# Feed-forward weights of a hybrid decoder layer loaded as 2 MB transfers, two neighbouring ring slots at a time

## The chip, the cores and the metric

The kernel runs on all eight cores of one Trainium2 chip. Each core computes 64 of the 512 tokens (with a few rows of its predecessor for the causal convolutions) and streams every weight of the layer from memory; nothing is exchanged between cores. The metric is the device time of the slowest core, in microseconds.

## The reference

The layer is a mixer and a gated MLP, each followed by a layer norm over `alpha * x + sublayer(x)`. The change lies in the second part:

```python
def conv_ffn(x, w_gate_up, ffn_conv_w, w_down):      # x (1, 512, 2048)
    gu = causal_dwconv(jnp.einsum('bsd,df->bsf', x, w_gate_up), ffn_conv_w)   # 3 taps, 2 * 5632 wide
    g, u = gu[..., :FFN_DIM], gu[..., FFN_DIM:]
    return jnp.einsum('bsf,fd->bsd', jax.nn.silu(g) * u, w_down)              # 5632 -> 2048

x = layer_norm(DEEPNORM_ALPHA * x + mix, ln1_g[l], ln1_b[l])
x = layer_norm(DEEPNORM_ALPHA * x + conv_ffn(x, w_gate_up[l], ffn_conv_w[l], w_down[l]), ln2_g[l], ln2_b[l])
```

Ahead of it, the mixer makes one input projection, latent attention with rotary positions for eight heads, a short gated convolution, and one output projection (`w_out`). All weights are float32.

## The kernel before

**Stages and ring.** The weights are cut into stages of 128 partitions x 2048 float32, 1 MB each, 8 KB in one run per partition. Stages go by number `s`: 8 for inputs and the key/value projection (`S_KV`), 4 for `w_q`, 24 for `w_mix`, 3 for `w_uq`, 16 for `w_out`, and from `S_FFN` on 132 for the feed-forward part (`S_END` is the end). `place(s)` adds the places of two matrices (`w_uk`, `w_uv`) that are loaded into the same ring and used as they are. The ring `raw` has `RAW` = 12 slots. From place `MORE_FROM` on, when the mixer's buffers are free (semaphore `ov_done`), two slots more (`raw_more`) join it, `RING` = 14. `slot_at(p)` gives the slot of place `p`, `laps_at(p)` how often that slot has been filled, `previous_in_slot(p)` whose data it held before.

**Splitting.** Float32 products are made from two parts. ScalarE rounds a stage to float32r (`high_of_piece`, L391, `wh`), VectorE subtracts that from the stage (`low_of_piece`, L396, `wl`). TensorE multiplies: 12 matmuls of 512 columns in a gate/up stage (L536), 8 in a down stage (L833). `wh` and `wl` hold `SPLIT` = 4 stages. The raw slot is free once its `wl` is made (semaphore `split_lo`).

**Queue of transfers.** All weight transfers are issued by SyncE (SP), in the order of the stages, from one queue. `load(s, source)` waits in `wait_free(place(s))` until the slot's previous stage has been split, then issues one transfer (L479) whose end raises `raw_landed[slot]`. ScalarE waits for that in `high_of_piece`, through `landed(s, n)`.

**Order of the feed-forward part.** There are 11 chunks of 512 columns of gate and up: 8 gate/up stages for a chunk, then 4 down stages of the chunk before; the downs of the last 4 chunks (16 stages) come at the end. The last five stages (`LATE`) are split in quarters, but for the very last one, which TensorE reads unsplit (L809). The last three (`PIECED`) are also loaded in quarters, each with its own semaphore (L483, 256 KB); the other 129 are loaded whole. After the last product VectorE adds the parts (L1421), takes the layer norm's statistics (L1433) and finishes (L1467, L1475), and the result is stored.

Of the kernel before, what the change touches and what calls it, by code (L numbers as in the profile page):

```python
# [23 lines left out]
P = 128  # L24
# [26 lines left out]
NB = D_MODEL // 512  # L51
# [18 lines left out]
RAW = 12  # L70
MORE = 2
EARLY = 2
LATE = 5
LAST_DOWNS = 4
PIECED = 3
SPLIT = 4
WARM_LN = 10
STAGE = 2048
# [7 lines left out]
S_FFN = S_OUT + 16  # L86
KV_UNIT = SEQ + KV_WIDE
S_END = S_FFN + 12 * CHUNKS
# [24 lines left out]
def mix_stage(j):  # L113

    return S_MIX + j if j < 4 else S_UQ + 3 + j - 4
# [9 lines left out]
def place(s):  # L125
    return s + (s >= UK_PLACE) + (s >= UV_PLACE - 1)


MORE_FROM = place(S_FFN) - 3
RING = RAW + MORE  # L130


def slot_at(p):

    if p < MORE_FROM:
        return p % RAW
    q = (p - MORE_FROM) % RING
    return RAW + q if q < MORE else (MORE_FROM + q - MORE) % RAW


def laps_at(p):

    if p < MORE_FROM:
        return p // RAW
    i = slot_at(p)
    first = 0 if i >= RAW else (MORE_FROM - i + RAW - 1) // RAW
    return first + (p - MORE_FROM) // RING


def previous_in_slot(p):  # L150

    if p < MORE_FROM:
        return p - RAW
    q = p - MORE_FROM
    return p - RING if q >= RING else (MORE_FROM - RAW + q - MORE if q >= MORE else -1)
# [5 lines left out]
def downs_after(c):  # L161

    return range(DEFERRED, CHUNKS) if c == CHUNKS - 1 else range(c - 1, c) if 0 < c <= DEFERRED else range(0)


def gate_stage(c):
    return S_FFN if c == 0 else S_FFN + 8 + 12 * (c - 1) - 4 * max(0, c - DEFERRED - 1)


def down_stage(c):  # L170
    return S_FFN + 8 + 12 * c + 8 if c < DEFERRED else S_END - 4 * (CHUNKS - c)


def up_waits(c):

    return not downs_after(c)
# [11 lines left out]
def hybrid_layer(nc, consts, masks, vectors, positions, x_rows, x_kv, w_q, w_uq, w_uk, w_uv,  # L188
                 w_mix, w_out, w_gate_up, w_down, kv_gain, ln2_g, ln2_b, out):
    with ExitStack() as ctx:  # L190
        def sb(name, shape, dt=F32, stack=ctx):
            return stack.enter_context(nc.sbuf_tensor(name, shape, dt))

        def sem(name):
            return ctx.enter_context(nc.semaphore(name))
# [7 lines left out]
        raw = sb("raw", [P, RAW, STAGE])  # L203
# [41 lines left out]
        with ExitStack() as ffn_only:  # L245
            def ff_sb(name, shape, dt=F32):
                return sb(name, shape, dt, ffn_only)
# [8 lines left out]
            raw_more = ff_sb("raw_more", [P, MORE, STAGE])  # L256
# [3 lines left out]
        def raw_at(p):  # L260

            i = slot_at(p)
            return raw[:, i, :] if i < RAW else raw_more[:, i - RAW, :]

        uk = raw_at(UK_PLACE).rearrange("p (h r) -> p h r", r=KV_RANK)
        uv = raw_at(UV_PLACE).rearrange("p (k n) -> p k n", k=KVT)

# [51 lines left out]
        raw_landed = [sem(f"raw_landed{j}") for j in range(RING)]  # L319
# [31 lines left out]
        def length(s):  # L351

            return 2 * KV_UNIT if S_KV <= s < S_Q else STAGE

        def pieces(s):

            return [(a * length(s) // 4, b * length(s) // 4) for a, b in zip(cuts(s), cuts(s)[1:])]
# [5 lines left out]
        def pieces_to(s, n=0):  # L363

            return sum(len(pieces(q)) for q in range(s) if q not in UNSPLIT) + n + 1

        def landed(s, n):

            if s in piece_landed:
                return piece_landed[s][n], 16  # L370
            return landed_at(place(s))

        def landed_at(p):
            i = slot_at(p)
            return raw_landed[i], 16 * (laps_at(p) + (i >= EARLY))

        def raw_of(s):
            return raw_at(place(s))
# [57 lines left out]
        def store(eng, h):  # L436

            for n in range(2):
                cols = slice(n * 512, (n + 1) * 512)
                eng.wait_ge(out_ready, n + 1)  # L440
                eng.dma_start(out.rearrange("t (b h c) -> t h b c", h=2, c=256)[:, h, 2 * n:2 * n + 2, :],
                              total[h * OWN:(h + 1) * OWN, cols].rearrange("t (b c) -> t b c", c=256)).then_inc(out_written, 16)
# [7 lines left out]
        block = ctx.enter_context(nc.Block())  # L450

        @block.sync
        def _(sp):
            def wait_free(p):


                last = previous_in_slot(p)
                if p >= MORE_FROM and last < 0:
                    sp.wait_ge(ov_done, 1)
                elif last == UK_PLACE:  # L460
                    sp.wait_ge(qa_done, 1)
                elif last == UV_PLACE:
                    sp.wait_ge(ov_done, 1)
                elif last >= 0:
                    s = last - (last > UK_PLACE) - (last > UV_PLACE)
                    sp.wait_ge(split_lo, pieces_to(s, len(pieces(s)) - 1))

            def load_unsplit(p, source):
                wait_free(p)
                sp.dma_start(raw_at(p), source).then_inc(raw_landed[slot_at(p)], 16)  # L470

            def load(s, source):

                wait_free(place(s))
                if s in piece_landed:
                    for n in range(len(pieces(s))):
                        load_piece(s, n, source)
                else:
                    sp.dma_start(raw_of(s)[:, 0:length(s)], source).then_inc(raw_landed[slot_at(place(s))], 16)  # L479

            def load_piece(s, n, source):
                a, b = pieces(s)[n]
                sp.dma_start(raw_of(s)[:, a:b], source[:, a:b]).then_inc(piece_landed[s][n], 16)  # L483

            for g in range(8):
                load(S_KV + g, x_kv[g])
                if g == 5:
                    sp.dma_start(const[:], consts).then_inc(const_landed, 16)
                    sp.dma_start(pos[:], positions).then_inc(pos_landed, 16)
            sp.dma_start(vec[:], vectors).then_inc(vec_landed, 16)  # L490
            sp.dma_start(kvg[0:1, :], kv_gain.unsqueeze(0)).then_inc(kvg_landed, 16)
            for g in range(4):
                load(S_Q + g, w_q[g])
            for j in range(4):
                load(mix_stage(j), w_mix[j])
            for n in range(3):
                load(S_UQ + n, w_uq[n])
            sp.dma_start(mask_in, masks).then_inc(masks_landed, 16)
            for j in range(4, 24):
                if j == UK_BEFORE:  # L500
                    load_unsplit(UK_PLACE, w_uk)
                load(mix_stage(j), w_mix[j])
            for j in range(16):
                if 24 + j == UV_BEFORE:
                    load_unsplit(UV_PLACE, w_uv)
                load(S_OUT + j, w_out[j])
                if j == 15:
                    sp.wait_ge(b_turned, 2)
                    sp.dma_start(res[:], x_rows).then_inc(rows_landed, 16)
            for c in range(CHUNKS):  # L510
                for j in range(8):
                    load(gate_stage(c) + j, w_gate_up[8 * c + j])
                for d in downs_after(c):
                    for n in range(NB):
                        load(down_stage(d) + n, w_down[4 * d + n])
                if c == SPREAD_FROM - 2:
                    sp.wait_ge(mask_ready, 1)
                    sp.wait_ge(p_turned, BLOCKS)
                    for v, dst in ((ln2_g, gain), (ln2_b, bias)):
                        sp.dma_start(dst[0:2, :].rearrange("h (n c) -> h n c", c=256),  # L520
                                     v.rearrange("(n h c) -> h n c", h=2, c=256)).then_inc(ln2_landed, 16)
            store(sp, 0)
            sp.wait_ge(out_written, 16 * 4)
# [974 lines left out]
def tiled(w, lead):  # L1498


    rows, cols = w.shape
    v = w.reshape(rows // 512, 4, P, cols // 512, 512)
    v = v.transpose(3, 0, 2, 1, 4) if lead == "block" else v.transpose(0, 3, 2, 1, 4)
    return np.ascontiguousarray(v.reshape(-1, P, STAGE))


def with_weights(xt, w):

    v = np.concatenate([xt.reshape(4, P, 2, 2, SEQ), w.reshape(4, P, 2, 2, KV_WIDE)], axis=4)
    return np.ascontiguousarray(v.transpose(0, 2, 1, 3, 4).reshape(8, P, 2 * KV_UNIT))  # L1510


def laid_out(x, positions, w_in, q_norm_g, w_uq, kv_norm_g, w_ukv, conv_w, w_out, ln1_g, ln1_b, w_gate_up,
             ffn_conv_w, w_down, ln2_g, ln2_b):

    def cut(a, b):
# [5 lines left out]
    gate_up = w_gate_up[0].reshape(D_MODEL, 2, CHUNKS, 512).transpose(0, 2, 1, 3).reshape(D_MODEL, 2 * FFN)  # L1522
# [13 lines left out]
        "w_mix": tiled(np.concatenate([cut(a + h * halves, a + (h + 1) * halves) for a, h in (  # L1536
            (C_COL, 0), (X_COL, 0), (B_COL, 0), (C_COL, 1), (X_COL, 1), (B_COL, 1))], axis=1), "block"),
        "w_out": np.concatenate([tiled(w_out[0][g * 512:(g + 1) * 512], "group") for g in OUT_GROUPS]),
        "w_gate_up": tiled(gate_up, "block"),
        "w_down": tiled(w_down[0], "group"),  # L1540
        "kv_gain": np.ascontiguousarray(kv_norm_g[0]),
        "ln2_g": np.ascontiguousarray(ln2_g[0]), "ln2_b": np.ascontiguousarray(ln2_b[0]),
    }
# [34 lines left out]
```

## Time and profile before

| | |
|---|---|
| time, median of 3 runs | 609.27 us (608.71 to 609.34) |
| profiled execution, its own time | 608.45 us |
| its span on the slowest core (core 4) | 606.7 us (601.1 to 606.7 over the cores) |
| busy: TensorE, VectorE, ScalarE | 92%, 85%, 68% of the span |
| moved from memory by one core | 197.64 MB, 327 GB/s over the span |
| 16 DMA engines, queue of the weights | 96.3% of the span |

The profile shows one execution. An engine's busy share is an average over stages with different limits; what sets the end is read from the chain of work that ended last, and what an engine waited for from the idle time ahead of its instructions. The share of a DMA queue is the time of its packets over 16 engines and the span: it says that the engines had work, not that they moved it at their own speed. A matmul is counted as busy for longer than the step from one to the next, as they overlap.

### The profile page before, as it was taken

The page shows a single profiled execution, that of the slowest core. Times are in us where ns is not written, and L with a number is a line of the kernel's source. Part 1 is how long each engine was busy: PE and PEld are TensorE (multiplying, and loading weights), DVE is VectorE, ACT ScalarE, POOL GpSimd, SP SyncE. Part 2 cuts the span into 40 slices and gives each one's busy share as a digit, 9 for nine tenths or more (in the row PEclk, how much of TensorE's full clock was granted, in tenths as well). Part 3 has the DMA queues.
Part 4 walks back from the last instruction along what each step waited for, and adds up shares of the span by engine and source line. Part 5 has one row for each costly group of instructions (what it writes and reads, how often), then busy time and mean ns, then how long its engine had stood idle before and what let it go on. Part 6 is the DMA issues. An engine that isn't in the chain of part 4 may idle for free.

```text
span 606.7 us, 6576 instructions; the slowest of 8 cores (601.1 to 606.7 us)
## 1 busy us (share of the span) xinstructions
PE 559.6 (92%) x2575; PEld 357.9 (59%) x2575; DVE 517.5 (85%) x473; ACT 410.2 (68%) x342; POOL 0.2 (0%) x4
## 2 busy tenths in 40 slices
PE   5998998999999989999999999999898998989783
PEld 5975674566765646665666566655544555546452
DVE  3897978766778889999988999997888878989887
ACT  4669866555557777777667777766666666666683
POOL 0000000000000000000000000000000000000000
PEclk9999999999999989999999999999999898998997
DMA  8999999999979999999999999999999999999991
GB/s 251 321 337 348 345 331 343 335 342 349 335 256 331 341 349 346 346 327 340 345 345 344 342 325 342 348 340 346 344 329 341 344 343 342 337 338 340 345 295 44
DMA packets 30015, 198.59 MB, mean 327 GB/s; under 512 B 3467, under 2 KB 4252, under 8 KB 7134
## 3 DMA queue, kind: packets, MB, share of 16 engines
q1 hardware_dynamic: 29696, 197.91, 96.3%
q8 instruction: 20, 0.33, 0.2%
q10 hardware_dynamic: 288, 0.26, 0.1%
q14 instruction: 11, 0.09, 0.0%
HBM read 197.64 MB, written 0.52 MB: 327 GB/s over the span
## 4 chain that ended last, share of the span: by engine, by line
DMA 40%; PE 34%; DVE 18%; ACT 5%; issue 1%; SPq 0%; DVEq 0%; ACTq 0%
PE psum L536 26%; DMA raw<-in_w_down 22%; DVE wl L396 14%; DMA raw<-in_w_gate_up 11%; DMA raw<-in_w_mix 5%; ACT wh L391 4%; DMA raw<-in_x_kv 2%; PE psum L666 1%; PE psum L642 1%; PE psum L833 1%; DVE y L1385 1%; PE psum L643 1%; DVE y_tap L1382 1%; PE psum L846 1%; PE psum L676 1%
## 5 line engine op out<-in xcount | busy, mean ns | idle before, releaser
L396 DVE TENSOR_TENSOR wl<-raw,wh 128x2048 fp32r<-128x2048 f32 (+3 forms) x180 | 375.5, 2103 | 72.2 <-ACT wh L391 71.3
L391 ACT CAST wh<-raw 128x2048 fp32r<-128x2048 f32 (+3 forms) x180 | 314.3, 1761 | 136.1 <-PE psum L536 50.3
L536 PE MATMUL psum<-wh,x1h 128*66 128x512 f32 x352 | 141.5, 402 | 5.8 <-DVE wl L396 3.9
L536 PE MATMUL psum<-wl,x1h 128*66 128x512 f32 x352 | 140.3, 399 | 0.0
L536 PE MATMUL psum<-wh,x1l 128*66 128x512 f32 x352 | 139.6, 397 | 0.0
L833 PE MATMUL psum<-wh,acts 128*128 128x512 f32 x172 | 71.9, 418 | 8.8 <-DVE wl L396 8.8
L536 PEld LDWEIGHTS psum<-wh,x1h 128*66 128x66 f32 x352 | 48.8, 139 | 46.4 <-DVE wl L396 9.2
L833 PE MATMUL psum<-wl,acts 128*128 128x512 f32 x172 | 68.9, 401 | 0.0
L536 PEld LDWEIGHTS psum<-wh,x1l 128*66 128x66 f32 x352 | 48.7, 138 | 34.1 <-issue 1.6
L536 PEld LDWEIGHTS psum<-wl,x1h 128*66 128x66 f32 x352 | 48.8, 139 | 30.2 <-issue 1.6
L536 PE MATMUL psum<-wh,xth 128*66 128x512 f32 (+1 forms) x160 | 63.5, 397 | 0.0
L536 PE MATMUL psum<-wh,xtl 128*66 128x512 f32 (+1 forms) x160 | 63.0, 394 | 0.0
L536 PE MATMUL psum<-wl,xth 128*66 128x512 f32 (+1 forms) x160 | 63.0, 394 | 0.0
L396 DVE TENSOR_TENSOR wl<-raw_more,wh 128x2048 fp32r<-128x2048 f32 x20 | 45.6, 2288 | 5.0 <-ACT wh L391 4.9
L833 PEld LDWEIGHTS psum<-wh,acts 128*128 128x128 f32 x172 | 32.9, 191 | 22.9 <-DVE wl L396 11.5
L391 ACT CAST wh<-raw_more 128x2048 fp32r<-128x2048 f32 x20 | 37.9, 1904 | 12.3 <-DMA raw_more<-in_w_gate_up 6.7
L833 PEld LDWEIGHTS psum<-wl,acts 128*128 128x128 f32 x172 | 33.0, 192 | 6.7
L536 PEld LDWEIGHTS psum<-wh,xtl 128*66 128x66 f32 (+1 forms) x160 | 21.9, 137 | 14.9
L536 PEld LDWEIGHTS psum<-wl,xth 128*66 128x66 f32 (+1 forms) x160 | 22.0, 137 | 13.8
L536 PEld LDWEIGHTS psum<-wh,xth 128*66 128x66 f32 (+1 forms) x160 | 22.0, 137 | 13.8 <-issue 0.3
L565 PE MATMUL psum<-wh 128*128 128x320 f32 x64 | 20.6, 323 | 7.9 <-DVE wl L396 7.9
L565 PE MATMUL psum<-wl,wh 128*128 128x320 f32 x64 | 20.3, 317 | 0.0
(180 smaller groups left out, 399.1 us busy)
## 6 DMA issues: line engine op xcount, KB each, us to landing
raw<-in_w_gate_up SPq DMA_DIRECT2D x76, 1024.0 KB, 29.9
raw<-in_w_down SPq DMA_DIRECT2D x35, 1024.0 KB, 32.4
raw<-in_w_mix SPq DMA_DIRECT2D x24, 1024.0 KB, 31.9
raw<-in_w_out SPq DMA_DIRECT2D x14, 1024.0 KB, 21.6
raw_more<-in_w_gate_up SPq DMA_DIRECT2D x12, 1024.0 KB, 32.4
raw_more<-in_w_down SPq DMA_DIRECT2D x6, 1024.0 KB, 31.3
raw<-in_x_kv SPq DMA_DIRECT2D x6, 832.0 KB, 15.1
raw<-in_w_q SPq DMA_DIRECT2D x4, 1024.0 KB, 24.4
```

Source lines behind the costliest of these rows:

```text
L391: nc.scalar.copy(wh[:, s % SPLIT, a:b], raw_of(s)[:, a:b]).then_inc(split_hi, 1)
L396: nc.vector.tensor_tensor(wl[:, s % SPLIT, a:b], raw_of(s)[:, a:b], wh[:, s % SPLIT, a:b].bitcast(F32), ALU.subtract).then_inc(split_lo, 1)
L536: ins = pe.matmul(dst, v(k), w[:, k, :], start=(first and k == 0 and q == 0), stop=(last_ and k == 3 and q == 2))
L565: last = pe.matmul(bank(B_KV[t])[:, 0:KV_WIDE], v[:, k, tok], w[:, k, SEQ:KV_UNIT], start=(s == S_KV and k == 0 and q == 0), stop=(s == S_ ...
L642: pe.matmul(dst, qat[:, r, q], ct[:, r, :], start=(r == 0), stop=False)
L643: pe.matmul(dst, qrt[:, q], krt[:], start=False, stop=False)
L666: last = pe.matmul(bank(B_PV[b % 2])[:, r * Q_MAX:r * Q_MAX + n], ctok[:, t, r * P:(r + 1) * P], pt[:, t, 0:n], start=(t == 0), stop=(t == ...
L676: last = pe.matmul(bank(B_OV[h // 4])[:, (h % 4) * ROWS:(h % 4 + 1) * ROWS], uv[:, r, h * VDIM:(h + 1) * VDIM], oct_[:, r, h * ROWS:(h + 1 ...
L833: last = pe.matmul(bank(B_DOWN[n]), acts[:, c % LAST_DOWNS, k, :], w[:, k, :], start=(c == 0 and k == 0 and q == 0), stop=(c == last_into( ...
L846: last = pe.matmul(bank(B_DOWN[n])[0:OWN, k * P:(k + 1) * P], x1t[:, 4 * n + k, BACK:ROWS], scaled_ident, start=False, stop=False)
L1382: dve.tensor_tensor(dst, gu[:, :, k:k + OWN], w, ALU.mult).then_inc(counted, 1)
L1385: dve.tensor_tensor(y[:, side], y[:, side], y_tap[:, side, part], ALU.add).then_inc(counted if part == 0 else ready, 1)
```

## The change

The weights `w_gate_up` and `w_down` are laid out on the host in pairs of stages: partition `p` of stage `2i` is followed by partition `p` of stage `2i+1`, 16 KB in one run. SyncE loads such a pair with one transfer of 2 MB into two neighbouring slots, after waiting until both are free, and the transfer raises the semaphore of the first slot only; `landed` of either stage of the pair looks at that semaphore. For this the slots are shifted by one (a pair starts in an even slot), `raw_more` joins the ring one place later, and the count expected of a slot's semaphore follows. All feed-forward stages are paired but the last four: one is loaded whole and three in quarters, as before. ScalarE, VectorE and TensorE do the same work stage by stage.

```diff
-MORE_FROM = place(S_FFN) - 3
+MORE_FROM = place(S_FFN) - 2
 RING = RAW + MORE
 def slot_at(p):
     if p < MORE_FROM:
-        return p % RAW
+        return (p + 1) % RAW
     q = (p - MORE_FROM) % RING
-    return RAW + q if q < MORE else (MORE_FROM + q - MORE) % RAW
+    return RAW + q if q < MORE else (MORE_FROM + q - MORE + 1) % RAW
...
-    first = 0 if i >= RAW else (MORE_FROM - i + RAW - 1) // RAW
+    first = 0 if i >= RAW else (MORE_FROM - (i - 1) % RAW + RAW - 1) // RAW
...
+def paired(s):
+    return S_FFN <= s < S_END - PIECED - 1
...
+        def raw_pair_at(p):
+            i = slot_at(p)
+            v = raw[:, i:i + 2, :] if i < RAW else raw_more[:, i - RAW:i - RAW + 2, :]
+            return v.rearrange("p s n -> p (s n)")
...
-            return landed_at(place(s))
+            return landed_at(place(s - (s - S_FFN) % 2 if paired(s) else s))
...
-            return raw_landed[i], 16 * (laps_at(p) + (i >= EARLY))
+            return raw_landed[i], 16 * (laps_at(p) + (not 1 <= i <= EARLY))
...
+            def load_pair(s, source):
+                if paired(s):
+                    wait_free(place(s))
+                    wait_free(place(s + 1))
+                    sp.dma_start(raw_pair_at(place(s)), source).then_inc(raw_landed[slot_at(place(s))], 16)
+                else:
+                    for n in range(2):
+                        load(s + n, source[:, n * STAGE:(n + 1) * STAGE])
...
             for c in range(CHUNKS):
-                for j in range(8):
-                    load(gate_stage(c) + j, w_gate_up[8 * c + j])
+                for j in range(4):
+                    load_pair(gate_stage(c) + 2 * j, w_gate_up[4 * c + j])
                 for d in downs_after(c):
-                    for n in range(NB):
-                        load(down_stage(d) + n, w_down[4 * d + n])
+                    for n in range(2):
+                        load_pair(down_stage(d) + 2 * n, w_down[2 * d + n])
...
+def in_pairs(v):
+    return np.ascontiguousarray(v.reshape(-1, 2, P, STAGE).transpose(0, 2, 1, 3).reshape(-1, P, 2 * STAGE))
...
-        "w_gate_up": tiled(gate_up, "block"),
-        "w_down": tiled(w_down[0], "group"),
+        "w_gate_up": in_pairs(tiled(gate_up, "block")),
+        "w_down": in_pairs(tiled(w_down[0], "group")),
```

## Rows read from the trace of the kernel before

**Rows 1.** The page: DMA share in 40 slices (tenths); queue: packets, MB, share.

```profile
DMA  8999999999979999999999999999999999999991
...
q1 hardware_dynamic: 29696, 197.91, 96.3%
```

**Rows 2.** Windows, 240 to 570 us, cores 0 and 1: busy (count), clock, DMA share, GB/s.

```profile
240.00:570.00 330.00, 309.28 (x1361) 190.19 (x1359) 301.46 (x242) 233.44 (x161) 0.00 (x0) 0.99 1.00 340
...
240.00:570.00 330.00, 308.26 (x1364) 190.20 (x1363) 302.44 (x243) 234.05 (x161) 0.00 (x0) 1.00 1.00 340
```

**Rows 3.** Waits by engine, 350 to 580 us: us in total, times, longest.

```profile
ACT wh L391 <- DMA raw<-in_w_gate_up: 32.5, 33, 1.9
...
ACT wh L391 <- DMA raw<-in_w_down: 20.1, 18, 1.8
```

**Rows 4.** The chain that ended last, in order of time: start us, us, what.

```profile
54.87 16.64 PE psum L536 x72
...
353.24 32.71 DMA raw<-in_w_down
...
502.11 33.91 DMA raw<-in_w_gate_up
...
579.69 1.91 ACT wh L391
581.62 11.92 DVE wl L396 x17
593.55 0.33 DVE total L1421
```

**Rows 5.** The page, DMA issues, then the DMA view: count, KB each, us to landing.

```profile
raw<-in_w_gate_up SPq DMA_DIRECT2D x76, 1024.0 KB, 29.9
raw<-in_w_down SPq DMA_DIRECT2D x35, 1024.0 KB, 32.4
...
raw_more<-in_w_gate_up SPq DMA_DIRECT2D x12, 1024.0 KB, 32.4
raw_more<-in_w_down SPq DMA_DIRECT2D x6, 1024.0 KB, 31.3
...
raw<-in_w_down SPq DMA_DIRECT2D x12, 256.0 KB, 16.8
```

**Rows 6.** ScalarE in order of time: start us, us, what, [idle before <- releaser].

```profile
576.39 1.91 ACT L391 CAST wh<-raw 128x2048 fp32r<-128x2048 f32 x1 [1.17 <-DMA raw<-in_w_down]
579.69 1.90 ACT L391 CAST wh<-raw 128x2048 fp32r<-128x2048 f32 x1 [1.39 <-DMA raw<-in_w_down]
582.14 2.18 ACT L391 CAST wh<-raw 128x512 fp32r<-128x512 f32 x4 [0.55 <-DMA raw<-in_w_down]
584.73 6.91 ACT L391 CAST wh<-raw 128x512 fp32r<-128x512 f32 x12 [0.40 <-DMA raw<-in_w_down]
```

**Rows 7.** VectorE in order of time, the same stretch.

```profile
578.33 2.29 DVE L396 TENSOR_TENSOR wl<-raw,wh 128x2048 fp32r<-128x2048 f32 x1 [0.79 <-ACT wh L391]
581.62 11.92 DVE L396 TENSOR_TENSOR wl<-raw,wh 128x2048 fp32r<-128x2048 f32 x17 [1.00 <-ACT wh L391]
593.47 1.78 DVE L1421 TENSOR_TENSOR total<-psum,total 64x256 f32<-64x256 f32 x4
```

**Rows 8.** ScalarE in order of time, 199 to 205 us.

```profile
199.46 1.91 ACT L391 CAST wh<-raw 128x2048 fp32r<-128x2048 f32 x1 [0.86 <-PE psum L536]
202.22 1.92 ACT L391 CAST wh<-raw 128x2048 fp32r<-128x2048 f32 x1 [0.85 <-PE psum L536]
```

**Rows 9.** DMA view of 240 to 570 us: packets in all, then by queue.

```profile
DMA packets 15434, 112.37 MB, mean 341 GB/s; under 512 B 1715, under 2 KB 1731, under 8 KB 1731
...
q1 hardware_dynamic: 15419, 112.16, 99.7%
q8 instruction: 11, 0.18, 0.2%
```

**Rows 10.** DMA view of 582 to 590 us, when quarters are loaded.

```profile
DMA packets 1326, 2.46 MB, mean 308 GB/s; under 512 B 149, under 2 KB 149, under 8 KB 1318
...
q1 hardware_dynamic: 1326, 2.46, 99.0%
```

**Rows 11.** Windows of 1 us on core 1, then on core 0.

```profile
core 1: us, PE busy (x) PEld busy (x) DVE busy (x) ACT busy (x) POOL busy (x), PEclk, DMA share, GB/s
...
170.00:171.00 1.00, 1.00 (x9) 0.67 (x8) 0.00 (x0) 0.52 (x1) 0.00 (x0) 1.00 1.01 426
171.00:172.00 1.00, 1.00 (x6) 0.63 (x5) 0.00 (x0) 1.00 (x1) 0.00 (x0) 1.00 1.00 418
...
core 0: us, PE busy (x) PEld busy (x) DVE busy (x) ACT busy (x) POOL busy (x), PEclk, DMA share, GB/s
...
169.00:170.00 1.00, 1.00 (x6) 0.61 (x5) 1.00 (x3) 0.33 (x2) 0.00 (x0) 1.00 0.23 98
170.00:171.00 1.00, 1.00 (x6) 0.55 (x5) 0.05 (x1) 0.00 (x0) 0.00 (x0) 1.00 0.19 57
```

**Rows 12.** SyncE in order of time, 150 to 184 us.

```profile
168.54 0.80 SPq L479 DMA_DIRECT2D raw_more<-in_w_out  x2
169.39 0.43 SPq L479 DMA_DIRECT2D raw<-in_w_out  x1
171.58 0.31 SPq L509 DMA_DIRECT2D res<-in_x_rows  x1
171.93 9.78 SPq L479 DMA_DIRECT2D raw<-in_w_gate_up  x6
```

**Rows 13.** Waits of SyncE, the whole run: us in total, times, longest.

```profile
SPq L479 <- DVE wl L396: 337.0, 146, 11.7
...
SPq L479 <- PE psum L676: 9.2, 1, 9.2
```

**Rows 14.** Down transfers issued from 220 to 240 us: time from issue to landing.

```profile
DMA to landing us min/median/max: 13.6/13.9/15.3
```

**Rows 15.** SyncE in order of time, 385 to 400 us.

```profile
390.07 12.09 SPq L479 DMA_DIRECT2D raw<-in_w_down  x4
```

**Rows 16.** Windows of 30 us, core 4, the fastest and the slowest of 240 to 570.

```profile
300.00:330.00 30.00, 30.00 (x142) 19.05 (x142) 27.24 (x24) 19.89 (x12) 0.00 (x0) 1.00 1.00 345
330.00:360.00 30.00, 29.38 (x132) 18.67 (x131) 29.09 (x22) 23.54 (x16) 0.00 (x0) 1.00 1.00 335
```

## The prediction

> **What bounds the kernel now.** I read the page's queue line first: the packets of the weights' queue take 96.3% of the time of all 16 DMA engines, and by the slices the engines' share dips once, in the twelfth [rows 1]. The reader is to see there that the kernel is a stream of weights with compute beside it. The windows say how fast the stream runs: from 240 to 570 us, with the share at 1.00, 340 GB/s on core 0 and on core 1 [rows 2]; the other six cores show 340 or 341. A stage of 1.0486 MB takes 1.0486 / 0.340 = 3.08 us. Then the waits of 350 to 580 us: ScalarE, first to touch a stage, waits 33 times for gate/up stages and 18 times for down stages, 32.5 and 20.1 us in all [rows 3], so late in the run every stage is taken as it lands. The chain agrees: late on it is made of transfers of some 34 us with a cast and a subtraction between them, and after the last landing on it (579.69 us) it runs on VectorE [rows 4]. Earlier, from 55 to 353 us, the chain is on TensorE and VectorE [rows 4], but the DMA slices stay full but for that dip [rows 1]: compute only eats up stages that have landed ahead, and the end is set by the stream and by what follows its last stages. Two prices decide: the time per MB, and the work behind the last landings.
>
> **How many transfers change.** The feed-forward part has 88 gate/up stages (76 + 12) and 44 down stages (35 + 6 whole, three in 12 quarters) [rows 5]. The last four stay as they are; 128 stages become 64 pairs. They stream for 64 x 2 x 3.08 = 395 us.
>
> **The tail.** Name the stages by their distance to the end: S-6 is split whole, S-5 to S-2 are split in quarters, S-1 is used unsplit. S-6 and S-5 are the last pair. Before, ScalarE starts S-6 at 579.69 after waiting for its landing, and the four quarters of S-5 at 582.14, again after a wait for the landing; the 12 quarters of S-4 to S-2 follow at 584.73 [rows 6]. VectorE starts S-6 at 581.62 and is busy without a gap until 593.54: one whole stage (2.29) and 16 quarters (0.60 each), 17 instructions, 11.92 us [rows 7]. These 17 instructions are the chain [rows 4]. With the pair, S-6 is announced only when S-5 has landed as well. The bytes come in the same order at the same rate, so that is 582.14 instead of 579.69, 2.45 us later. VectorE then has the same 17 instructions and no gap to take the delay up. ScalarE would do the whole stage (1.9), four quarters (2.2) and 12 quarters (6.9) from 582.14 on and be done at 593.1, ahead of VectorE at each step, and the landing of S-4 (584.73) is behind it by then. So everything behind moves by **+2.45 us**. The bounds are the steps between landings here: 2.45 from S-6 to S-5, 3.30 from S-7 (576.39) to S-6 [rows 6]. I take 2.45, since it is the very step. In other pairs the first stage is late in the same way, and this costs nothing: the stream doesn't wait for it, and in a pair's 6.16 us VectorE needs 2 x 2.29 and TensorE 2 x 2.76 (the step of the casts while they waited for TensorE, 199.46 to 202.22 [rows 8]).
>
> **The rate.** The trace of before has no 16 KB transfer of weights, so I bound this. A packet of 8 KB takes 0.997 x 16 x 330 us over 15419 - 1715 packets = 384 ns from 240 to 570 us [rows 9] (the 1715 small ones are the semaphores). Around 170 us core 1 streams at 426 GB/s while core 0, which waits for attention, moves 57 and 98 GB/s [rows 11] (each core's time counts from its own start, so the two may be off by a microsecond or so); 426 GB/s is 16 x 8192 / 426 = 308 ns a packet. So 384 - 308 = 76 ns of a packet is time in which an engine waits for something that the two cores share, and both are held at the same 340. If that is a limit in bytes per second, fewer packets gain **0**. That is one end.
>
> The other end is a price per packet that doesn't hide. When quarters are loaded, 582 to 590 us, a 2 KB packet takes 0.99 x 16 x 8 us over 1326 - 149 = 107.7 ns [rows 10], four of them 431 ns against 384 for one of 8 KB: 15.6 ns for each of three extra packets. A pair saves 8 packets on each engine (256 of 8 KB become 128 of 16 KB), 64 x 8 x 15.6 ns = **8.0 us** at most. Against this price: those quarters also read 2 KB out of every 8 KB of memory, so the row mixes packet size with the pattern of addresses. I take 0, as the row on the quiet neighbour is about this very size of packet and shows that the engines could go 25% faster if the partner let them.
>
> The Trainium skill, HBM Reference, in the sections on specifications, says that the two cores of a memory domain share its bandwidth, some 358 GB/s each, while one alone reaches about 425 GB/s. The rows, 340 with both and 426 beside a quiet partner, agree; by that rule the rate's term is 0, and larger transfers bring nothing here.
>
> **Waiting for two slots.** SyncE now waits until both slots are free. A slot comes free about every 2.8 to 3.1 us, so a pair is issued up to 3.1 us later than its first stage was. Behind that wait stand only the next transfers. It costs nothing as long as the engines have work queued. Least is queued after the mixer's layer norm: down transfers issued from 220 to 240 us land 13.6 us later at least [rows 14]. Less their own 3.08 that is 10.5 us of backlog; 7.4 us are left. If that cover were gone, each microsecond of dry queue would be one at the end. Late in the run the issue itself is held up, four transfers taking 12.09 us on SyncE [rows 15], with 33 us to landing; half as many transfers may be issued earlier, which helps nothing in a queue that is never empty. `wait_free` held SyncE 337 us in all [rows 13], on an engine that does nothing else.
>
> **The slot numbers.** `MORE_FROM` moves by one. SyncE stops 9.2 us for attention's end [rows 13], at the place that reuses the slot of `w_uv`, and then issues it, two stages into `raw_more`, one into `raw`, the rows of x and six gate/up stages [rows 12]. After the change the one into `raw` comes ahead of the two, into a slot that was split long before, and attention still holds the same place. The first pair needs the two slots that were next anyway, while 4 MB and the rows of x, 14 us, are queued. Cost 0. The waits on one semaphore for two stages and the host's layout cost nothing on the chip.
>
> **Sum.** 608.45 (the profiled execution) + 2.45 + 0 = 610.9 us; its span would be 609.1. The median of the runs shown lies 0.82 above that execution, so I forecast 610.9 + 0.8 = **611.7 us**, +0.4%. Its own range is 610.6 to 612.8, from the steps of 2.45 to 3.30 and a gain of 1 us at the rate.
>
> **Rival A, a price per packet that shows: faster.** The 15.6 ns of the quarters is a cost of each packet, both cores' limit being a matter of how often an engine has a read under way and not of bytes. Then 608.45 + 2.45 - 8.0 + 0.8 = 603.7 us. From a gain of 2.5 + 1.2 us on it decides for faster. For it: a 2 KB packet costs more per byte also with both cores running. Against it: the 426 GB/s.
>
> The Trainium skill, DMA: Bandwidth & Descriptors, section Bandwidth, asks for at least 1 MiB per transfer and gives 341 GB/s at 1 MB and 425 at 16 MB for a core alone. Here transfers of 1 MB already give 426 beside a quiet partner [rows 11], as some eleven are queued; so the trace doesn't bear out that a larger one is faster for its size.
>
> **Rival B, gain and tail cancel: no change.** A third of A's gain (2.5 us) is real, 609.3 us.
>
> **Rival C, the longer runs stream worse: slower.** The engines walk through memory in other steps, 16 KB at each place, and two neighbours on one memory get in each other's way more. The one row with packets of 16 KB, instruction fetches, has 0.2% x 16 x 330 / 11 = 0.96 us for one [rows 9], with rounding 0.72 to 1.2, where two of 8 KB take 0.77. Windows of 30 us differ by chance between 345 and 335 [rows 16]. At 335 for the pairs it is 395 x 5 / 335 = 5.9 us more, 617.6 us. It stands apart from the forecast once the rate falls by over 0.3%. That the queue runs dry after the layer norm is counted here.
>
> **Rival D, the change doesn't do what it says.** If a run of 16 KB is cut into two packets, A can't be, and the forecast stands; it has no share of its own.
>
> **How the numbers follow.** Forecast 0.45, A 0.26, B 0.13, C 0.16. This kernel's measurement can tell some 0.2% (1.2 us) from no change. Faster by more: A and a little of B, 0.27. Within: the rest of B and the nearest part of the forecast and of A, 0.18. Slower: 0.55. The range leaves out A beyond 603.8 and most of C beyond 616.
>
> **What the profile after would show.** In the weights' queue 8192 packets and 1024 semaphores (64 x 16) fewer than 29696, or the cut is real. 16 KB packets at 768 ns and 340 GB/s from 240 to 570 us: forecast; 345 to 347: A; 335: C. ScalarE's whole stage and the quarters after it back to back near the end, with one wait ahead of both, and VectorE's 17 instructions starting some 2.5 us later. The share at 0.99 or more through 180 to 250 us, or the queue runs dry. I'd be wrong above all if the rate moves by more than 0.6%, as 395 us hang on it and only 2.45 on the tail.

## The result and the profile after

The changed kernel takes 607.91 us (median of 11 runs, the kernel before beside it 610.37), a ratio of 0.9962 with a 95% interval of 0.9945 to 0.9979. Run again beside other kernels it came to 0.9952 (0.9937 to 0.9967). It is faster by 0.4%, some 2.3 to 2.9 us; I had forecast 0.4% slower, 611.7 us against 609.3. The ratios, and the mean spans given below, leave out executions in which the cores of one die show a lower granted clock, while the medians hold them.

The page of the changed kernel, its span, packets and queue:

```profile
span 605.0 us, 6576 instructions; the slowest of 8 cores (600.3 to 605.0 us)
...
DMA packets 20799, 198.59 MB, mean 328 GB/s; under 512 B 2443, under 2 KB 3228, under 8 KB 6110
...
q1 hardware_dynamic: 20480, 197.91, 96.3%
...
HBM read 197.64 MB, written 0.52 MB: 328 GB/s over the span
```

Against [rows 1] the weights' queue has 20480 packets for 29696, which is 8192 packets of data and 1024 of semaphores fewer: a run of 16 KB is one packet. The bytes are the same. The page's DMA issues, count, KB each, us to landing:

```profile
raw<-in_w_gate_up SPq DMA_DIRECT2D x38, 2048.0 KB, 27.6
raw<-in_w_down SPq DMA_DIRECT2D x17, 2048.0 KB, 34.6
...
raw_more<-in_w_gate_up SPq DMA_DIRECT2D x6, 2048.0 KB, 34.0
raw_more<-in_w_down SPq DMA_DIRECT2D x3, 2048.0 KB, 26.2
```

38 + 17 + 6 + 3 = 64 pairs. The windows of 240 to 570 us on cores 0 and 1, columns as in [rows 2]:

```profile
240.00:570.00 330.00, 310.32 (x1365) 190.76 (x1364) 302.29 (x244) 231.26 (x162) 0.00 (x0) 0.99 1.00 344
...
240.00:570.00 330.00, 311.42 (x1373) 192.17 (x1372) 304.09 (x244) 232.85 (x162) 0.00 (x0) 0.99 1.00 344
```

This is the row that decides. 344 GB/s for the 340 of [rows 2]. Over the eight cores the rows show 344, 344, 342, 343, 343, 343, 345 and 345 (mean 343.6) for 340, 340, 341, 341, 341, 340, 340 and 341 (340.5), and in the second profile of the changed kernel 344.3. So the stream runs 0.9 to 1.1% faster at the same share of 1.00.

SyncE at attention's end, to be held against [rows 12]:

```profile
151.60 12.29 SPq L489 DMA_DIRECT2D raw<-in_w_out  x4
168.87 0.94 SPq L489 DMA_DIRECT2D raw_more<-in_w_out  x2
171.90 0.31 SPq L529 DMA_DIRECT2D res<-in_x_rows  x1
172.33 9.78 SPq L500 DMA_DIRECT2D raw<-in_w_gate_up  x3
```

Four `w_out` stages are issued by 163.9 us, and two into `raw_more` follow the stop. The kernel before issues three ahead of the stop and three after it [rows 12]; its three ahead, from the same view as [rows 12]:

```profile
151.27 8.01 SPq L479 DMA_DIRECT2D raw<-in_w_out  x3
```

So one stage more is queued while SyncE waits, and the dip is gone. Core 0's window of 164 to 172 us, in the kernel before:

```profile
164.00:172.00 8.00, 8.00 (x56) 6.31 (x55) 5.20 (x4) 3.93 (x5) 0.00 (x0) 1.00 0.68 246
```

and after:

```profile
164.00:172.00 8.00, 8.00 (x56) 6.33 (x55) 5.20 (x4) 3.92 (x5) 0.00 (x0) 1.00 0.99 344
```

The end, first ScalarE, then VectorE (columns as in [rows 6]):

```profile
572.57 3.71 ACT L401 CAST wh<-raw_more 128x2048 fp32r<-128x2048 f32 x2 [1.20 <-DMA raw_more<-in_w_down]
578.08 10.24 ACT L401 CAST wh<-raw 128x2048 fp32r<-128x2048 f32 x17 [1.80 <-DMA raw<-in_w_down]
```

```profile
574.51 4.49 DVE L406 TENSOR_TENSOR wl<-raw_more,wh 128x2048 fp32r<-128x2048 f32 x2 [0.64 <-ACT wh L401]
580.02 11.93 DVE L406 TENSOR_TENSOR wl<-raw,wh 128x2048 fp32r<-128x2048 f32 x17 [1.02 <-ACT wh L401]
591.87 1.78 DVE L1441 TENSOR_TENSOR total<-psum,total 64x256 f32<-64x256 f32 x4
```

Where [rows 6] has S-6 and the quarters of S-5 as two landings 2.45 us apart, here the 17 casts run as one block behind a wait of 1.80 us, and VectorE's 17 instructions take 11.93 us without a gap, as in [rows 7]. The waits of 350 to 580 us, for [rows 3]:

```profile
ACT wh L401 <- DMA raw<-in_w_gate_up: 30.6, 17, 2.9
...
ACT wh L401 <- DMA raw<-in_w_down: 23.3, 11, 2.6
```

About half as many waits, each longer (30.6 us in 17 for 32.5 in 33): when a pair has landed, its second stage is there already. The wait of the down transfers issued from 220 to 240 us, for [rows 14], and SyncE's own waits, for [rows 13]:

```profile
DMA to landing us min/median/max: 13.9/14.4/14.8
```

```profile
SPq L476 <- DVE wl L406: 343.8, 63, 15.1
SPq L489 <- DVE wl L406: 88.4, 32, 5.9
```

The least time from issue to landing is 13.9 us for a transfer that itself takes some 6.1 us at 344 GB/s, so the queue doesn't run dry, though SyncE now waits longer for slots (343.8 + 88.4 us for 337.0). From 180 to 250 us the share is 0.99 on one core and 1.00 on the others.

### The profile page after: what moved, and what is told of

Its sections match the earlier page's. It is cut to its first block, busy times and chain, and to the rows that moved or that the text cites. A ratio compares the mean times of both kernels' runs of the same rounds, so it can differ in the third digit from the quotient of the medians.

```text
span 605.0 us, 6576 instructions; the slowest of 8 cores (600.3 to 605.0 us)
## 1 busy us (share of the span) xinstructions
PE 559.5 (92%) x2575; PEld 358.5 (59%) x2575; DVE 516.6 (85%) x473; ACT 406.7 (67%) x342; POOL 0.2 (0%) x4
## 3 DMA queue, kind: packets, MB, share of 16 engines
q1 hardware_dynamic: 20480, 197.91, 96.3%
## 4 chain that ended last, share of the span: by engine, by line
PE 37%; DMA 36%; DVE 19%; ACT 5%; issue 1%; SPq 0%; DVEq 0%; ACTq 0%
PE psum L556 29%; DMA raw<-in_w_gate_up 18%; DVE wl L406 15%; DMA raw<-in_w_down 6%; DMA raw_more<-in_w_gate_up 6%; DMA raw<-in_w_mix 5%; ACT wh L401 4%; DMA raw<-in_x_kv 2%; PE psum L686 1%; PE psum L662 1%; PE psum L853 1%; DVE y L1405 1%; PE psum L663 1%; DVE y_tap L1402 1%; PE psum L866 1%
## 5 line engine op out<-in xcount | busy, mean ns | idle before, releaser
L556 PEld LDWEIGHTS psum<-wl,xth 128*66 128x66 f32 (+1 forms) x160 | 22.3, 139 | 13.9 <-issue 0.4
L801 PE MATMUL psum<-const,total 66*128 66x66 f32 x88 | 9.6, 231 | 13.6 <-ACT total L1081 7.5
```

The costliest lines, as they stand in the source:

```text
L556: ins = pe.matmul(dst, v(k), w[:, k, :], start=(first and k == 0 and q == 0), stop=(last_ and k == 3 and q == 2))
L801: last = pe.transpose(bank(B_GUT[side])[:, k * ROWS:(k + 1) * ROWS], gu_sb[:, side, k * P:(k + 1) * P], ident[0:ROWS, 0:ROWS])
```

## The experiments

"Single" below is a transfer of 1 MB as in the kernel before, "pair" one of 2 MB. Every kernel ran with the kernel before beside it, and each figure below is its ratio to that, with the 95% interval.

**The changed kernel again.** No edit.

> The changed kernel once more, beside the others of this call. Both theories: 0.996 of the kernel before, as measured (some 2.3 us less).

0.9952 (0.9937 to 0.9967). The gain repeats.

### Where does the gain come from: attention's end or the rate?

When I saw the dip gone, this was my first theory: one stage more before the stop, worth 1.05 MB or 3.1 us. Two kernels took it apart. The kernel before with the stop moved alone:

```diff
-MORE_FROM = place(S_FFN) - 3
+MORE_FROM = place(S_FFN) - 2
```

> Single 1 MB transfers, as in the kernel before; only MORE_FROM moves by one place, so that raw_more joins the ring one stage later. Theory 1 (the gain is the dip of the stream at attention's end): SyncE issues one more w_out stage before it stops for attention, the windows from 150 to 180 us move 1.05 MB more, and the kernel is 3.1 us faster, ratio 0.995. Theory 2 (the gain is the rate of the larger transfers): nothing changes, ratio 1.000.

1.0013 (0.9995 to 1.0032). Core 0's windows of it:

```profile
164.00:172.00 8.00, 8.00 (x54) 6.17 (x54) 4.77 (x4) 4.25 (x4) 0.00 (x0) 1.00 1.01 341
240.00:570.00 330.00, 307.96 (x1354) 190.69 (x1353) 298.85 (x240) 230.91 (x159) 0.00 (x0) 0.99 1.00 340
```

The dip is filled, 341 GB/s where the kernel before has 246, the rate later on is the old 340, and nothing is gained. The dip was also smaller than a stage: from 150 to 180 us the eight cores of the kernel before show 306, 331, 295, 327, 301, 322, 292 and 327 GB/s (mean 313), and here the mean is 331. That is 0.54 MB a core, or 1.6 us of stream: cores 1, 3, 5 and 7, which stop for attention as well, move nearly as much in those 30 us as with the dip filled. And the changed kernel with the old stop:

```diff
+                if j == 13:
+                    sp.wait_ge(ov_done, 1)
                 load(S_OUT + j, w_out[j])
```

> The changed kernel, but SyncE waits for attention's end ahead of the same w_out stage as in the kernel before. Theory 1: 3.1 us slower than the changed kernel, ratio 1.001, the dip at 170 us is back. Theory 2: as the changed kernel, ratio 0.996.

0.9993 (0.9973 to 1.0013); core 4's windows of it:

```profile
164.00:172.00 8.00, 8.00 (x53) 6.17 (x52) 6.05 (x6) 4.62 (x5) 0.00 (x0) 1.00 0.47 174
240.00:570.00 330.00, 311.45 (x1365) 191.62 (x1364) 300.70 (x242) 230.52 (x161) 0.00 (x0) 0.99 1.00 344
```

The dip is back, the rate is still 344. In the time it costs 2.5 us against the changed kernel run beside it (0.9952, with an interval that doesn't touch this one). Taken alone this spoke for theory 1, the other kernel against it, so both were run again:

> Single transfers with MORE_FROM moved alone, once more. If filling the dip of the stream is worth its bytes (1.05 MB, 3.1 us): ratio 0.995. If it is given back: ratio 1.000 to 1.001 as before.

> The changed kernel with SyncE's old stop for attention's end, once more. If the old stop costs the pairs 2.5 us: ratio 0.999. If the first comparison was chance and the dip is given back (the neighbour takes the bandwidth): ratio 0.996.

1.0002 (0.9983 to 1.0021) and 0.9961 (0.9943 to 0.9980). With single transfers the moved stop gains nothing, twice. With pairs the old stop gives 0.9993 and 0.9961 where the new one gives 0.9962 and 0.9952: 0 to 2.5 us, and the interval of the second run overlaps those of the changed kernel. Theory 1 falls as the explanation: it wanted 3.1 us in both, and both intervals with single transfers leave at most 1.0 us.

The spans of all cores say more about the rest. Averaged over the eight cores, the old stop makes the pairs end 0.3 and 0.6 us later (602.8 and 603.0 us for the 602.4 of the changed kernel in its second run), hardly more than the scatter of some 0.5 us. But two neighbouring cores (0 and 1, 2 and 3, and so on) then end 3.1 and 3.4 us apart instead of 1.5, and the metric counts the slowest core. So with pairs the stop seems to act mostly by how evenly neighbours end; with single transfers the mean span is 0.4 and 0.5 us longer with the dip filled, within that scatter. What the moved stop is worth in the changed kernel, between 0 and 2.5 us, stays open.

### What makes the rate: packets, transfers or addresses?

Three kernels take these apart. The first has pairs as 2 MB transfers, from the old layout, in two runs of 8 KB per partition:

```diff
-            return v.rearrange("p s n -> p (s n)")
+            return v
...
-                    sp.dma_start(raw_pair_at(place(s)), source).then_inc(raw_landed[slot_at(place(s))], 16)
+                    sp.dma_start(raw_pair_at(place(s)), source.rearrange("s p n -> p s n")).then_inc(raw_landed[slot_at(place(s))], 16)
...
-                    load_pair(gate_stage(c) + 2 * j, w_gate_up[4 * c + j])
+                    load_pair(gate_stage(c) + 2 * j, w_gate_up[8 * c + 2 * j:8 * c + 2 * j + 2])
...
-        "w_gate_up": in_pairs(tiled(gate_up, "block")),
-        "w_down": in_pairs(tiled(w_down[0], "group")),
+        "w_gate_up": tiled(gate_up, "block"),
+        "w_down": tiled(w_down[0], "group"),
...
```

> The changed kernel with the weights in their old layout: one transfer of 2 MB per pair, but in runs of 8 KB (two per partition). Theory 1 (the rate goes by the packets: each costs some 8 ns that doesn't hide): packets of 8 KB again, 340 GB/s from 240 to 570 us, the tail stays 2 us longer, ratio 1.002. Theory 2 (it is the number of transfers and of their semaphores, or the queue's depth): 343.5 GB/s and ratio 0.996, as the changed kernel. Theory 3 (it is where in memory the engines read): 340 GB/s, as theory 1.

1.0087 (1.0053 to 1.0121). Windows of cores 0 and 4, then core 0's queue in that stretch:

```profile
240.00:570.00 330.00, 309.60 (x1363) 191.24 (x1362) 300.85 (x243) 230.47 (x161) 0.00 (x0) 0.99 1.00 339
...
240.00:570.00 330.00, 309.88 (x1359) 191.08 (x1357) 299.30 (x242) 229.21 (x160) 0.00 (x0) 0.99 0.99 340
...
q1 hardware_dynamic: 14503, 111.68, 99.4%
```

With the number of transfers, their semaphores and the waits for slots all as in the changed kernel, the rate is back at 339 and 340 (all cores 339 to 341). So larger transfers by themselves bring nothing to the rate; what is left of them is the cost at the end. The time missed the expected ratio of 1.002: it is 5.3 us (3.2 to 7.4) above the kernel before. The mean span of the eight cores is 3.6 us above it (608.3 for 604.7 us), about what the late end alone will cost below (3.2 us by the same measure); the rest is the slowest core lying further above the mean, and why it does is not shown. The profiled execution, 610.67 us, was the shortest of the six, and no trace shows the longer ones.

Single transfers from the new layout, 8 KB runs at a pitch of 16 KB:

```diff
-                    load(gate_stage(c) + j, w_gate_up[8 * c + j])
+                    load(gate_stage(c) + j, w_gate_up[4 * c + j // 2][:, j % 2 * STAGE:(j % 2 + 1) * STAGE])
...
-                        load(down_stage(d) + n, w_down[4 * d + n])
+                        load(down_stage(d) + n, w_down[2 * d + n // 2][:, n % 2 * STAGE:(n % 2 + 1) * STAGE])
...
```

> The kernel before with the new layout of the weights, read by single 1 MB transfers: 8 KB runs at a pitch of 16 KB. Theory 1: 340 GB/s, ratio 1.000. Theory 2: the same. Theory 3: 343.5 GB/s, 4 us less, ratio 0.993.

0.9998 (0.9985 to 1.0012), and the old rate on cores 0 and 4:

```profile
240.00:570.00 330.00, 310.03 (x1365) 191.45 (x1363) 302.57 (x244) 233.42 (x161) 0.00 (x0) 0.99 1.00 339
...
240.00:570.00 330.00, 309.93 (x1366) 191.69 (x1364) 302.81 (x243) 234.38 (x160) 0.00 (x0) 0.99 1.00 340
```

So it isn't the layout in memory by itself either. Last, the other way: each feed-forward stage stored as two blocks, single transfers in runs of 4 KB.

```diff
+                    sp.dma_start(raw_of(s).rearrange("p (h n) -> p h n", h=2), source.rearrange("h p n -> p h n")).then_inc(
+                        raw_landed[slot_at(place(s))], 16)
...
+def in_halves(v):
+    return np.ascontiguousarray(v.reshape(-1, P, 2, STAGE // 2).transpose(0, 2, 1, 3))
...
```

> The kernel before with each feed-forward stage stored as two blocks, so that one 1 MB transfer has runs of 4 KB. Theory 1: eight packets more per engine and MB at some 8 ns, 2% off the rate, 333 GB/s from 240 to 570 us, 8 us slower, ratio 1.013. Theories 2 and 3: 340 GB/s, ratio 1.000.

1.0152 (1.0133 to 1.0171), 9.3 us slower. Core 0's window and its queue:

```profile
240.00:570.00 330.00, 305.45 (x1344) 187.15 (x1342) 293.82 (x234) 228.18 (x156) 0.00 (x0) 0.99 0.99 333
...
q1 hardware_dynamic: 28513, 109.86, 99.3%
```

333 GB/s, as worked out beforehand from a price per packet. (The quarters of the last three stages keep their runs of 2 KB.) The three rates give the price: an engine moves its share of a stage in 1.0486 MB / 333.3 = 3.146 us with 16 packets (333.3 is the mean of the eight cores' rows here), in 3.080 with 8 (340.5) and in 3.052 with 4 (343.6). That is 8.3 ns for each of eight packets more and 7.0 ns for each of four fewer (8.6 with the 344.3 of the second profile). With both cores streaming, each packet costs some 7 to 9 ns that nothing hides. Theories 2 and 3 fall: neither the size of a transfer nor the layout alone moves the rate.

One thing these runs don't separate. In all of them one contiguous run is one packet, so a cost of each packet in the engine and a cost of each new place in memory would look the same. Nor was a run of 16 KB tried in a transfer of 1 MB. "A packet's cost" stands here for what one contiguous run costs beyond its bytes.

### The end

The kernel before with the late start of S-6 alone, nothing else of the pairs:

```diff
             nc.scalar.wait_ge(*landed(s, n))
+            if s == S_END - LATE - 1:
+                nc.scalar.wait_ge(*landed(s + 1, n))
```

> The kernel before, but ScalarE starts stage S-6 only when S-5 has landed too; nothing else of the pairs. If the tail of a pair is as I worked it out: VectorE's last 17 splits start 2 to 2.5 us later against the end of the stream, ratio 1.003 to 1.004. If something takes the delay up: ratio 1.000.

1.0058 (1.0039 to 1.0077), 3.5 us slower (2.4 to 4.7). ScalarE in order of time:

```profile
573.50 1.90 ACT L393 CAST wh<-raw_more 128x2048 fp32r<-128x2048 f32 x1 [0.98 <-DMA raw_more<-in_w_down]
576.71 1.90 ACT L393 CAST wh<-raw 128x2048 fp32r<-128x2048 f32 x1 [1.31 <-DMA raw<-in_w_down]
582.41 9.71 ACT L393 CAST wh<-raw 128x2048 fp32r<-128x2048 f32 x16 [3.80 <-DMA raw<-in_w_down]
```

From S-7 (576.71) to S-6 it is 5.70 us for the 3.30 of [rows 6], 2.40 more; ScalarE is idle for 3.80 of the 5.70. By the time as by the trace, nothing takes the delay up.

The changed kernel with its last pair as two single transfers, S-5 with a semaphore of its own:

```diff
-    return S_FFN <= s < S_END - PIECED - 1
+    return S_FFN <= s < S_END - LATE - 1
...
+            if s == S_END - LATE:
+                return odd_landed, 16
...
-                    sp.dma_start(raw_of(s)[:, 0:length(s)], source).then_inc(raw_landed[slot_at(place(s))], 16)
+                    done = odd_landed if s == S_END - LATE else raw_landed[slot_at(place(s))]
+                    sp.dma_start(raw_of(s)[:, 0:length(s)], source).then_inc(done, 16)
```

> The changed kernel with its last pair (stages S-6 and S-5) loaded as two single transfers. Theory 1 (a pair's first stage is announced late, and at the end nothing takes that up): 2.5 to 3.1 us faster than the changed kernel, ratio 0.991 to 0.992, and VectorE starts S-6 some 2.5 us earlier against the end of the stream. Theory 2 (the tail takes the delay up): ratio 0.996.

> The changed kernel with its last pair as two single transfers, once more beside the others of this call. Ratio 0.994 as before.

0.9941 (0.9917 to 0.9965) and 0.9928 (0.9902 to 0.9954), 0.7 to 2 us less than the changed kernel, where I had expected 2.5 to 3.1. VectorE in the second run:

```profile
574.09 4.49 DVE L408 TENSOR_TENSOR wl<-raw_more,wh 128x2048 fp32r<-128x2048 f32 x2 [0.65 <-ACT wh L403]
578.50 11.92 DVE L408 TENSOR_TENSOR wl<-raw,wh 128x2048 fp32r<-128x2048 f32 x17
```

The last wait is now ahead of the pair before (S-8 and S-7); from there VectorE works through 19 splits without a gap, so it starts S-6 later than that stage lands. With the last two pairs undone (`S_END - LATE - 3`, and a semaphore each for S-7 and S-5):

> The changed kernel with its last two pairs (stages S-8 to S-5) loaded as four single transfers, so that VectorE takes each of them as it lands. If the landing of whole pairs still sets the start of the last 17 splits with only one pair undone: 0.5 to 1 us less than that kernel, ratio 0.992. If the quarters' own landings set the end by now: the same as with one pair undone, ratio 0.994.

0.9918 (0.9890 to 0.9946), the fastest kernel here, though its interval overlaps those with one pair undone. ScalarE at its end, then VectorE:

```profile
575.08 1.91 ACT L403 CAST wh<-raw 128x2048 fp32r<-128x2048 f32 x1
577.43 2.19 ACT L403 CAST wh<-raw 128x512 fp32r<-128x512 f32 x4 [0.44 <-DMA raw<-in_w_down]
579.97 3.23 ACT L403 CAST wh<-raw 128x512 fp32r<-128x512 f32 x6 [0.35 <-DMA raw<-in_w_down]
583.37 3.98 ACT L403 CAST wh<-raw 128x512 fp32r<-128x512 f32 x6 [0.17 <-DMA raw<-in_w_down]
```

```profile
573.98 4.48 DVE L408 TENSOR_TENSOR wl<-raw_more,wh 128x2048 fp32r<-128x2048 f32 x2
578.39 11.92 DVE L408 TENSOR_TENSOR wl<-raw,wh 128x2048 fp32r<-128x2048 f32 x17
```

ScalarE waits for landings of the quarters (0.44, 0.35 and 0.17 us ahead of the last three groups), but that is not what sets the end: VectorE doesn't wait for ScalarE in these rows, and its trace has no gap from 562.45 us on. It starts the 17 splits at 578.39 us, about when it did with one pair undone (578.50). What is left at the end is VectorE's own work, and little of it is to be had from how the stages are loaded.

## Why the prediction was wrong

**The rate: this step failed.** I took a gain of 0, because 426 GB/s beside a quiet partner and 340 beside a busy one looked like a limit in bytes per second that both share, under which a packet's own cost would hide. The runs show 333, 340 and 344 GB/s with 4, 8 and 16 KB under the same sharing, so whatever the cores share doesn't cover a packet's cost: the two add up. Where in the engine or the memory those nanoseconds pass, the runs don't show. Rival A had the mechanism, a price per packet that shows; its price, 15.6 ns from the quarters, was twice what the runs show (7 to 9). That row mixes packet size with reading 2 KB out of every 8, a doubt that I had named; no run separates the two. The gain came out at half of A's, between B and A. Rival C, a slower stream (335 GB/s), didn't come about. The sign of being wrong that I had put first did: the rate moved by 0.9 to 1.1%, more than the 0.6% that I had set. At 8 ns, 8 packets fewer in each of 64 pairs give 64 x 8 x 8 ns = 4.1 us; by the rates, 395 us x (343.6 - 340.5) / 343.6 = 3.6 us, and 4.4 us with the 344.3 of the second profile. Taking 0 for the reason that the row was about this size of packet was the mistake: it showed how long a packet takes with and without a partner, not what a packet costs with one. Bounds of 0 and 8.0 with a value in their middle would have given some 608.

The rule that the Trainium skill, HBM Reference, gives in the section Specifications (TRN2), that the two cores of a domain share its bandwidth, fits these traces: 340 GB/s with both streaming, 426 for a moment beside a quiet partner. What I made of it, that larger runs bring nothing, doesn't hold. The Trainium skill, DMA: Bandwidth & Descriptors, section Why small descriptors are slow, names a fixed cost of a packet inside the engine on trn2, and says that putting several descriptors into one packet is only worth it up to 256 bytes a descriptor. These runs make the pieces themselves longer, which is another measure; with it a cost still shows at 8 KB, 1% of the rate.

**The tail: right in its mechanism, and in its size within the interval.** Forecast +2.45 us, with 3.30 as the bound. The late start alone costs 3.5 us (2.4 to 4.7) by the times and 2.40 by the trace. In the changed kernel undoing it gives back 0.7 to 2 us with one pair and 2.1 to 2.7 with two (0.9918 against 0.9952 and 0.9962 of 609 us).

**The slot numbers: misread.** I wrote that SyncE stops at the place that reuses the slot of `w_uv`. It stops at the first place of `raw_more`, which also waits for attention, and one place more ahead of it lets a stage through: the traces show the dip filled. I costed it at 0, and for single transfers nothing else was measured, but not for my reason: filling the dip adds traffic on this core and the time doesn't follow. That the 0 held there was luck, and with pairs it may be off by up to 2.5 us. Part of a dip is the partner's gain: [rows 11] shows core 1 at 426 GB/s about when core 0 moves 57, and cores 1, 3, 5 and 7 lost little over 150 to 180 us. Where the other 1.6 us go isn't shown.

**Two slots, the queue, rival D: right.** It takes 13.9 us to landing at least, the share stays at 0.99 or 1.00, and 16 KB is one packet.

**Sum.** With the rate's term as measured, 608.45 + 2.45 less 3.6 to 4.4 is 606.5 to 607.3 us for the profiled execution, and 607.3 to 608.1 with the 0.8 to a median. Measured 607.9, though this leaves the moved stop at 0. The sign hung on which of two terms of a few microseconds is the larger: with 0 in place of 3.6 to 4.4 us only the tail was left, and so the side was wrong. The forecast's own range, 610.6 to 612.8, misses the time; the wide one, 603.8 to 616, holds it only because it takes in rivals on both sides.

## What to carry to other kernels

In a kernel bound by its stream, count packets as well as bytes: with all eight cores streaming at 340 GB/s each, a packet of this kernel still costs some 8 ns, so longer contiguous runs per partition are worth 2% of the rate from 4 to 8 KB and 1% from 8 to 16 KB, while larger transfers in the same runs are worth nothing. Pair the transfers of the middle of the stream, where the first half's late announcement delays nothing that counts, and leave the last ones single, as there the delay goes to the end. And a dip in one core's stream is not by itself time to be won: look at the stream and the spans of its neighbours too.

## What the runs showed of the hardware

That the cost of a packet shows beside a shared memory was new to me: 333, 340 and 344 GB/s at 4, 8 and 16 KB. So was that filling a dip from 246 to 341 GB/s over 8 us changed nothing in the time that could be measured (1.0013 and 1.0002).
